# Expert weights through a ring of four 4 MB places instead of eight 2 MB places

**Trace summary.** The page is one execution under the profiler, slowest core; times in us unless marked ns, Lnnn a source line. Parts: engine busy times, 40 slices in busy tenths (PEclk is TensorE's granted clock), DMA queues, the critical chain, the costliest instruction groups (busy, mean ns, idle before and its releaser), DMA issues.

```text
span 1299.2 us, 15403 instructions
## 1 busy us (share of the span) xinstructions
PE 1207.8 (93%) x6185; PEld 616.2 (47%) x6185; DVE 411.1 (32%) x816; ACT 246.7 (19%) x482; POOL 5.6 (0%) x25
## 2 busy tenths in 40 slices
PE   7999999999999999999999999899999988999996
PEld 6889877877843333333333333333333333333332
DVE  7742555546342122222112223111212122121223
ACT  6543444523320000000000001000000001000001
POOL 1000000000000000000000000000000000000000
PEclk9999999999999999999999999999999999999999
DMA  9745332233988999999999999999999999999994
GB/s 308 252 104 201 124 108 88 86 111 148 345 327 347 428 430 429 430 427 430 429 429 429 430 427 428 428 430 428 429 429 430 428 427 431 429 428 429 430 428 181
DMA packets 56491, 450.76 MB, mean 347 GB/s; under 512 B 11588, under 2 KB 12900, under 8 KB 31748
## 3 DMA queue, kind: packets, MB, share of 16 engines
q1 hardware_dynamic: 56084, 448.27, 83.8%
q10 hardware_dynamic: 336, 1.44, 0.3%
HBM read 448.64 MB, written 1.05 MB: 346 GB/s over the span
## 4 chain that ended last, share of the span: by engine, by line
PE 69%; DMA 20%; DVE 8%; ACT 2%; issue 2%; SPq 0%; DVEq 0%; ACTq 0%
PE ps L1727 26%; DMA ring<-in_w_gate_up 16%; PE ps L1771 13%; PE ps L1334 4%; PE ps L1336 4%; PE ps L1335 4%; PE ps L1692 4%; PE ps L1428 3%; DMA extra<-in_w_gate_up 3%; PE ps L1761 1%; DVE early L1231 1%; DVE early L1234 1%; DVE early L1225 1%; DMA ring<-in_w_in 1%; DVE early L1227 1%
## 5 line engine op out<-in xcount | busy, mean ns | idle before, releaser
L1204 DVE TENSOR_TENSOR xs<-ps,xs 128x1024 f32<-128x1024 f32 x66 | 80.7, 1224 | 562.0 <-PE ps L1692 555.1
L1771 PE MATMUL ps<-ring,early 128*64 128x512 f32 x768 | 170.1, 595 | 16.5 <-ACT early L800 16.5
L1727 PE MATMUL ps<-ring,mT 128*64 128x512 f32 x768 | 177.4, 596 | 5.9 <-DMA ring<-in_w_gate_up 5.8
L1727 PE MATMUL ps<-ring,hT 128*64 128x512 f32 x768 | 176.8, 596 | 2.3 <-DMA ring<-in_w_gate_up 2.2
L795 ACT ACTIVATE early<-early 128x512 f32<-128x512 f32 x32 | 20.2, 630 | 549.1 <-DVE early L1225 549.1
L1727 PEld LDWEIGHTS ps<-ring,mT 128*64 128x64 f32 x768 | 54.0, 136 | 117.2 <-issue 115.5
L1771 PEld LDWEIGHTS ps<-ring,early 128*64 128x64 f32 x768 | 53.0, 137 | 117.0 <-issue 95.9
L1727 PEld LDWEIGHTS ps<-ring,hT 128*64 128x64 f32 x768 | 53.4, 136 | 112.4 <-issue 110.5
L1334 PE MATMUL ps<-hT_high,ring_high 128*128 128x256 f32 x288 | 86.9, 302 | 1.2 <-PE ps L1336 0.9
L1336 PE MATMUL ps<-hT_high,ring_low 128*128 128x256 f32 x288 | 82.7, 287 | 0.0
L1335 PE MATMUL ps<-hT_low,ring_high 128*128 128x256 f32 x288 | 82.7, 287 | 0.0
(11 more groups left out here) (295 smaller groups left out, 1290.6 us busy)
## 6 DMA issues: line engine op xcount, KB each, us to landing
ring<-in_w_gate_up SPq DMA_DIRECT2D x96, 2048.0 KB, 29.5
ring<-in_w_down SPq DMA_DIRECT2D x48, 2048.0 KB, 30.8
extra<-in_w_gate_up SPq DMA_DIRECT2D x32, 2048.0 KB, 27.2
extra<-in_w_down SPq DMA_DIRECT2D x16, 2048.0 KB, 30.8
ring<-in_w_in SPq DMA_DIRECT2D x11, 2048.0 KB, 8.7
ring<-in_w_mem_kv SPq DMA_DIRECT2D x2, 2048.0 KB, 10.2
ring<-in_w_out SPq DMA_DIRECT2D x2, 2048.0 KB, 7.9
ring<-in_w_in SPq DMA_DIRECT2D x4, 512.0 KB, 7.2
```

The lines of the kernel that those rows point to most:

```text
L1204: v.tensor_tensor(xs[:, b, :], ps[:, bank:bank + 2, :].rearrange("p h n -> p (h n)"), xs[:, b, :], ALU.add).then_inc(signal, 1)
L1727: i = mm(ps[half, k, :], x_of[:, c, :], places[pos][:, col:col + 512], start=c == 0, stop=c == KC - 1)
L1771: i = mm(ps[half, 5, :], lhs, places[pos][:, 1024 * r + 512 * h:1024 * r + 512 * h + 512], start=s == 0 and r == 0, stop=s == 1 and r == 3)
```

**Timings so far.**

| what | value |
|---|---|
| time, median of 3 runs | 1303.85 us (1303.8 to 1306.36) |
| profiled execution, own time | 1301.51 us |
| its span | 1299.2 us |
| TensorE matmul busy | 1207.8 us (93%) |
| VectorE busy | 411.1 us (32%) |
| ScalarE busy | 246.7 us (19%) |
| DMA moved | 450.76 MB, mean 347 GB/s |
| chain that ended last | PE 69%, DMA 20%, DVE 8%, ACT 2% |
| granted TensorE clock, mean | 0.995 |

**Computes.**

```python
def expert_block(args):
    e, toks = args
    xt = h_pad[toks]
    gu = xt @ w_gate_up[e] + b_gate_up[e]        # 1024 x 2048 weights
    g = jnp.minimum(gu[:, 0::2], SWIGLU_LIMIT)
    u = jnp.clip(gu[:, 1::2], -SWIGLU_LIMIT, SWIGLU_LIMIT)
    act = (u + 1.0) * g * jax.nn.sigmoid(SWIGLU_ALPHA * g)
    return act @ w_down[e] + b_down[e]           # 1024 x 1024 weights
```

**Modification.** The ring has four places of 4 MB. Gate/up of one expert comes in two transfers of 4 MB, with four rows (32 KB) contiguous per partition; the contraction rows of each chunk, the gains and the gather's view of the normed tokens are permuted to match. Down still comes in two transfers of 2 MB, both into one place, with a semaphore for each half. SyncE waits for a whole place.

```diff
--- before.py
+++ after.py
@@ -58,7 +58,7 @@
     LEVELS = T // CAP
     SCALE = HD ** -0.5
     MSCALE = P ** -0.5
-    SLOTS = 8
+    SLOTS = 4
     BLOCKS = 6
     NG_E = NE // GE
     PAIRS = NE // (2 * GE)
@@ -291,7 +291,8 @@
         router_done, route_step, route_exp, sel_table = (sem(n) for n in (
             "router_done", "route_step", "route_exp", "sel_table"))
         pos_done, tables_ready = sem("pos_done"), sem("tables_ready")
-        slot_full = [sem(f"slot_full{i}") for i in range(SLOTS)]
+        gate_up_full = [sem(f"gate_up_full{i}") for i in range(SLOTS)]
+        down_full = [[sem(f"down_full{i}_{s}") for s in range(2)] for i in range(SLOTS)]
         ring_used = sem("ring_used")
         sel_ready, gather_done, xt_ready, sg_ready = (sem(n) for n in (
             "sel_ready", "gather_done", "xt_ready", "sg_ready"))
@@ -362,15 +363,22 @@
         z = ps[0:HD, 0, 0:64].rearrange("p (k c) -> p k c", k=2)
 
 
-        def pair_of(m, s):
-            return m[:, s:s + 2, :].rearrange("p s n -> p (s n)")
-
-        places = ([pair_of(extra, s) for s in (0, 2)] + [pair_of(ring, s) for s in (4, 6, 8, 10)]
-                  + [pair_of(ring, s) for s in (0, 2)])
-
-        def turn_of(level, q, j, s):
-
-            return (BLOCKS * j + s) % SLOTS, 6 * (PAIRS * level + q) + (BLOCKS * j + s) // SLOTS
+        def quad_of(m, s):
+            return m[:, s:s + 4, :].rearrange("p s n -> p (s n)")
+
+        places = [quad_of(extra, 0), quad_of(ring, 4), quad_of(ring, 8), quad_of(ring, 0)]
+
+        def place_of(j, i):
+
+            return (3 * j + i) % SLOTS
+
+        def turn_of(level, q, j, i):
+
+            same = [place_of(jj, ii) for jj in range(2 * GE) for ii in range(3) if (ii == 2) == (i == 2)]
+            mine = [place_of(jj, ii) for jj in range(j + 1) for ii in range(3)
+                    if (ii == 2) == (i == 2) and (jj, ii) <= (j, i)]
+            pos = place_of(j, i)
+            return pos, same.count(pos) * (PAIRS * level + q) + mine.count(pos)
 
         block = ctx.enter_context(nc.Block())
 
@@ -426,8 +434,8 @@
                         for half in range(2):
                             sp.dma_start(pe[:, kv, HD * half:HD * half + HD], pk[0]).then_inc(consts_in, 16)
                     sp.dma_start(bmrow[MT:MT + KC, :], g_ffn[0].rearrange("(c p) -> c p", p=P)).then_inc(consts_in, 16)
-                    sp.dma_start(gains[:, 2, :].rearrange("p (s k) -> p s k", k=2),
-                                 g_ffn[0].rearrange("(s p k) -> p s k", p=P, k=2)).then_inc(late_in, 16)
+                    sp.dma_start(gains[:, 2, :].rearrange("p (s k) -> p s k", k=4),
+                                 g_ffn[0].rearrange("(s p k) -> p s k", p=P, k=4)).then_inc(late_in, 16)
                     sp.dma_start(wrout[:], w_chunks(w_router, 0, 0, NE)).then_inc(late_in, 16)
                     sp.dma_start(brouter[:, 0, :], b_router[0].partition_broadcast(P)).then_inc(late_in, 16)
                 if name == "merge1":
@@ -454,33 +462,32 @@
                     cols = min(n, 280) if i == 2 else n
                     sp.dma_start(wcols(name, n)[:, :, 0:cols], w_rows(w, c0, cols)).then_inc(full, 16)
 
-            def slot_load(j, s, e):
-                if s < KC // 2:
-                    src = w_gate_up[0, bass.ds(e, 1)].rearrange("a (s p k) n -> (a p) s (k n)", p=P, k=2)[:, s, :]
+            def slot_load(j, i, e):
+                pos = place_of(j, i)
+                if i < 2:
+                    src = w_gate_up[0, bass.ds(e, 1)].rearrange("a (s p k) n -> (a p) s (k n)", p=P, k=4)[:, i, :]
+                    sp.dma_start(places[pos], src).then_inc(gate_up_full[pos], 16)
                 else:
-                    src = w_down[0, bass.ds(e, 1)].rearrange("a (s m k) n -> (a m) s (k n)", m=P, k=4)[:, s - KC // 2, :]
-                pos = (BLOCKS * j + s) % SLOTS
-                sp.dma_start(places[pos], src).then_inc(slot_full[pos], 16)
+                    src = w_down[0, bass.ds(e, 1)].rearrange("a (s m k) n -> (a m) s (k n)", m=P, k=4)
+                    for s in range(2):
+                        sp.dma_start(places[pos][:, 4096 * s:4096 * s + 4096], src[:, s, :]).then_inc(down_full[pos][s], 16)
 
 
             sp.wait_ge(heads_done, len(closed))
-            for s in (0, 1):
-                slot_load(0, s, 0)
+            slot_load(0, 0, 0)
             sp.wait_ge(merged_ready, 2 * KC)
-            for s in (4, 5):
-                slot_load(0, s, 0)
-            for half in range(2):
-                sp.wait_ge(out_done, 4 * half + 4)
-                slot_load(0, 2 + half, 0)
-                slot_load(1, half, 1)
+            slot_load(0, 2, 0)
+            sp.wait_ge(out_done, KC)
+            slot_load(0, 1, 0)
+            slot_load(1, 0, 1)
 
             def item(level, q, j, skip=0):
 
-                for s in range(skip, BLOCKS):
-                    sp.wait_ge(ring_used, BLOCKS * (NE * level + 2 * GE * q + j) + s - SLOTS + 1)
-                    slot_load(j, s, 2 * GE * q + j)
-
-            item(0, 0, 1, 2)
+                for i in range(skip, 3):
+                    sp.wait_ge(ring_used, BLOCKS * (NE * level + 2 * GE * q + j - 1) + 2 * i)
+                    slot_load(j, i, 2 * GE * q + j)
+
+            item(0, 0, 1, 1)
             for j in range(2, 2 * GE):
                 item(0, 0, j)
             with sp.Fori(1, PAIRS) as q:
@@ -1672,7 +1679,7 @@
             mm(ps[:, 1, 2 * NE:3 * NE], triU[:, P:T], sel[:, 1, :], start=False, stop=True).then_inc(pos_done, 1)
             keep_warm(3)
 
-            xview = xn[:, :, :].rearrange("p b (s m k) -> p b s k m", m=P, k=2)
+            xview = xn[:, :, :].rearrange("p b (s m k) -> p b s k m", m=P, k=4)
 
             def gather(level, g, quarter, bank=2):
 
@@ -1680,7 +1687,7 @@
                 t.wait_ge(rows_scaled, 2 if quarter < 2 else 4)
                 for c in (2 * quarter, 2 * quarter + 1):
                     for b in range(TB):
-                        i = mm(ps[:, bank, GE * CAP * (c % 2):GE * CAP * (c % 2) + GE * CAP], xview[:, b, quarter, c % 2, :], S[:, b, :],
+                        i = mm(ps[:, bank, GE * CAP * (c % 2):GE * CAP * (c % 2) + GE * CAP], xview[:, b, c // 4, c % 4, :], S[:, b, :],
                                start=b == 0, stop=b == TB - 1)
                 i.then_inc(gather_done, 1)
 
@@ -1717,13 +1724,13 @@
                                    start=False, stop=False)
                     if c % 2 == 0:
                         t.wait_ge(xt_ready, quarters + c // 2 + 1)
-                    pos, turn = turn_of(level, q, j, c // 2)
-                    if c % 2 == 0:
-                        t.wait_ge(slot_full[pos], 16 * turn + 16)
+                    pos, turn = turn_of(level, q, j, c // 4)
+                    if c % 4 == 0:
+                        t.wait_ge(gate_up_full[pos], 16 * turn)
                     for k in range(2):
                         for h in range(2):
                             half = slice(64 * h, 64 * h + 64)
-                            col = 2 * F * (c % 2) + F * h + 512 * k
+                            col = 2 * F * (c % 4) + F * h + 512 * k
                             i = mm(ps[half, k, :], x_of[:, c, :], places[pos][:, col:col + 512],
                                    start=c == 0, stop=c == KC - 1)
                     if c % 2 == 1:
@@ -1762,13 +1769,13 @@
                 i.then_inc(actT_done, 1)
                 t.wait_ge(actT_copied, n + 1)
                 for s in range(2):
-                    pos, turn = turn_of(level, q, j, KC // 2 + s)
-                    t.wait_ge(slot_full[pos], 16 * turn + 16)
+                    pos, turn = turn_of(level, q, j, 2)
+                    t.wait_ge(down_full[pos][s], 16 * turn)
                     for r in range(4):
                         lhs = actT[:, P * r + 64 * s:P * r + 64 * s + 64]
                         for h in range(2):
                             half = slice(64 * h, 64 * h + 64)
-                            i = mm(ps[half, 5, :], lhs, places[pos][:, 1024 * r + 512 * h:1024 * r + 512 * h + 512],
+                            i = mm(ps[half, 5, :], lhs, places[pos][:, 4096 * s + 1024 * r + 512 * h:4096 * s + 1024 * r + 512 * h + 512],
                                    start=s == 0 and r == 0, stop=s == 1 and r == 3)
                     i.then_inc(ring_used, 1)
 
```

**Estimate beforehand.** With DMA always busy in the expert stage, perfect transfers could gain 10 us at most. From 1303.9 us, 8.4 us of later restart and landing gave 1312.3; less 3.5 us for long rows, 1308.8 us, range 1299 to 1315.

**After the run.** The edit hardly moved the run time (+0.34%).

| | kernel before | changed kernel |
|---|---|---|
| median of 20 runs | 1304.45 us | 1307.86 us |
| lowest to highest | 1299.34 to 1308.36 us | 1306.17 to 1311.07 us |
| profiled execution, own time | 1301.51 us | 1311.07 us |
| its span | 1299.2 us | 1308.8 us |
| granted TensorE clock, mean | 0.995 | 0.991 |

The ratio is 1.0034, with a 95% interval of 1.0022 to 1.0046: 4.4 us slower (2.9 to 6.0). In what follows, times come from these medians and ratios, and the traces are used for stretches inside one execution.

The account below looks back on a forecast made before the run.

Parts of the forecast that it names:

- Both terms of the forecast: Whole kernel: a loss of 8.4 us from later restart and landing, against a gain of 3.5 us from long rows.
- The stage is nearly level between the DMA engines and TensorE: Expert stage: DMA always busy at 429 GB/s, 29.3 us per expert; TensorE waits for weights only 8.0 + 2.1 us.
- A restart 3.5 us later, since a place is free only when both halves are: Down product of expert 0: first half frees at 394.3, both at 397.8, so the stream restarts 3.5 us later.
- The last expert goes on 4.9 us later, since it waits for 4 MB: Last expert, chunk 4: also needs chunks 6 and 7 landed, one 2 MB time, 4.9 us, later.
- A later landing in the last expert is paid in full: Last expert: everything behind the later landing is unchanged work, so its 4.9 us count whole.
- The two add up: Restart and landing together: the sum is 8.4 us, 1303.9 becomes 1312.3.
- The loads released later by the output projection find slack: Front of the kernel: 4 MB released later cost nothing, since the ring fills again before 390.
- Long rows bring 0 to 9 us, taken as 3.5: Gate/up rows of 32 KB: 0 to 1% more rate over 877 us from 396 to 1273, taken as 3.5 us.
- The 2% more rate: Strongest way to end faster: gate/up rate up 2%, 11.7 us against a loss of 8.4, ending at 1300.6; faster had chance 0.22.
- I count nothing: Gather: reads xn at stride 4 instead of 2, with no cost counted.

**Why the prediction came true, and which step of it did not.**

The changed kernel takes 1307.86 us, where 1304.45 was the time before: 4.4 us slower by the ratio (2.9 to 6.0). The forecast was 1308.8 us, 4.9 us slower. In what follows the stream is the flow of expert weights through the ring, a place is the part of the ring that is freed and loaded again as one, and a chunk is one of the eight contraction steps of the gate/up product. The main cause is the size of a place in the ring: four places of 4 MB with the old 16 KB rows and the old gather are 7.3 us slower (4.7 to 9.9), where the whole change is 4.4. The long rows give part of that back. Both terms of the forecast were somewhat too large, a loss of 8.4 us and a gain of 3.5, and the errors partly cancel.

- **The stage is nearly level between the DMA engines and TensorE.** This held. In the kernel before with nothing changed but that TensorE waits for 4 MB, chunk 4 was held by a transfer at 775.65 us and again 16 experts later, at 1248.32: the stream delivers one expert in 29.5 us, where the forecast took 29.3 from 429 GB/s. TensorE without waits for weights needs about 28.3 us for one: in the same kernel chunk 4 of the last two experts started at 1248.32 and 1277.58, 29.26 us apart with 0.92 us of waiting. So TensorE catches up by little more than 1 us per expert, after which the stream sets the end. The first wait for a transfer comes at 914 us in the kernel before and at 719 us in the changed one.
- **A restart 3.5 us later, since a place is free only when both halves are.** This held. The ring is full during the first expert, and the stream restarts when its down product frees a place. In the trace that load leaves 3.70 us into the down product before and 7.13 us into it after, 3.4 us later. Freeing places of 4 MB as a whole, with old rows and with each half waited for by itself, made the kernel 3.1 us slower (0.7 to 5.7).
- **The last expert goes on 4.9 us later, since it waits for 4 MB.** The size held: the kernel before, with nothing changed but that it waits for 4 MB, was 4.3 us slower (1.6 to 6.9), and its stretch from the restart to chunk 4 of the last expert grew from 873.6 to 878.8 us. The reading of it as a matter of the last expert did not hold. "A later landing in the last expert is paid in full" is true only where every expert ahead is held in the same way. With the second gate/up transfer split into two halves in every eighth expert, the last among them, so that chunk 4 needs only 2 MB there, the changed kernel came to 1307.1 us, some 0.8 us less and not 4.9: the last expert no longer waited, but TensorE reached it as late as ever. The wait that can be seen in one expert, 1.42 us here, is the most that a change to that expert can give.
- **The two add up.** 3.1 and 4.3 us, each measured by itself, make 7.4; both together, in 4 MB places with the old rows, were measured at 7.3 us. The intervals are some microseconds wide, so agreement to 0.1 us is luck; that the two add up is borne out by the traces, where the first cost lies ahead of the restart and the second behind it (from the restart to the end of the span 904.8 us before, 905.2 with places freed as a whole, 909.6 with the wait for 4 MB).
- **The loads released later by the output projection find slack.** This held, with less slack than was forecast. The DMA engines are idle at 340 to 350 us in the changed kernel (share 0.01), and yet the whole ring is issued by 388.2 us. It is not full before 390, as the forecast had it: the engines are still busy at 390 to 400 us (share 0.88) and run out of work only at about 399 (share 0.37 at 398 to 400, 0.00 at 400 to 402), some 3 us ahead of the restart at 401.83.
- **Long rows bring 0 to 9 us, taken as 3.5.** The size was about right, though no row stood behind the 3.5. One 2 MB piece takes 4.922 us where four kernels with 16 KB rows show 4.936 to 4.938, which is 2.7 us over 178 pieces (3.8 us when counted to the expert before the last). By the ratios, the place alone costs 7.3 us and the whole change 4.4, so long rows and gather together bring 2.9 us. The 2% more rate with which the kernel would have ended faster did not come: over 800 us the rate went from 429 to 430 GB/s. Long rows were not run without the large places, so their share stands on the trace. The Trainium skill, "DMA: Bandwidth & Descriptors", section "Where 436 GB/s comes from", puts the limit of the ports into on-chip memory at 435 GB/s. By that figure, as an estimate, the 429 GB/s of before left 1.4% at the most, and the trace does not contradict it: 430 over 800 us, and no more, with rows twice as long. The same section has transfers from device memory held to about 358 GB/s on its side; the traces of both kernels show 429 and 430, and the measurement decides.
- **"I count nothing" for the gather.** This step had no reason behind it, and that the price is near nothing was luck. The gather reads its weights at a stride of four floats instead of two, and each weight load went from 196 to 331 ns. The price in time is small all the same: with the permuted rows alone the kernel moved by 0.3 us (-1.7 to 2.1). Each gather inside an expert stands ahead of a wait for the activation, and that wait fell from 25.6 to 17.8 us in total, about the 32 x 0.25 us by which the gathers grew. Only the first four gather groups of expert 0 have no such wait behind them, and they delay the restart: from the last load of the output projection to the end of the first down product it is about 1 us more (352.73 to 401.62, 48.9 us, where the kernel with 4 MB places, old rows and the old gather has 348.32 to 396.23, 47.9 us). The Trainium skill, "SBUF — State Buffer", section "Door 1: The DMA port swizzle", says that memory lines are 16 bytes long and that an access pattern needs at least two hits in each for full speed. A stride of two floats has two, a stride of four has one, and the trace agrees with that: slower weight loads at the second only. The same note counts a stride of four floats as free; the 331 ns against 196 say otherwise, and the measurement decides.

What an attempt at repair showed: with the landing split in every eighth expert and the first load after the restart split as well, the kernel took 1306.4 us, only 0.7 us less than with the split landing, which the scatter doesn't separate from nothing. The two halves were through before TensorE had freed the next whole place, and the DMA engines ran short again (share 0.66 at 410 to 412 us). So a head start at one place is lost in part at the next, which comes free as late as ever. The best of the kernels with permuted rows was the one that kept eight places of 2 MB, at 1303.85 us.

What stays open is the long rows with halves freed and waited for everywhere, which a transfer of 4 MB doesn't allow, and the exact price of the gather, which lies within the scatter of the runs.

**What to carry to other kernels.**

Where a stream of weights runs all the time and compute is close behind it, the size of a transfer is also the unit in which places come free and data is released to compute. Here 2 MB more cost 3.1 us by the first, about the time in which compute frees them (3.4 us), and 4.3 us by the second, about the time in which they land (4.9 us), each once per kernel and not once per transfer. Against that stood a gain of 0.3% in rate, from 429 GB/s with rows of 16 KB that already kept the DMA engines busy all the time.

Undoing a delay in the last item alone doesn't tell what the delay costs when every item has it. Change it in all of them, or the item ahead hides the effect.

**What the runs showed of the hardware.**

- Rows of 32 KB per partition go as single packets (8193 fewer packets of 8 KB and over), and 2 MB of them take 4.922 us against 4.937 us for rows of 16 KB, as means over some 175 pieces.
- A 128x128 float32 weight load takes 196 ns at a stride of two floats and 331 ns at a stride of four, and the matmuls behind it 379 and 398 ns (medians; the ends of matmuls are modelled).
- Single executions differ by some microseconds ahead of the restart. The down product of expert 0, which is 7.09 us long in the kernel before, took 9.76 us in the kernel with 4 MB places freed as a whole and landing in halves, and 10.01 us in the kernel before that waits for 4 MB; their granted clock at 390 to 400 us is 0.68 and 0.66, and in the first it is 0.50 at 390 to 395, the lower of the two levels (1.2 GHz). In the kernel before with the permuted rows alone it took 8.78 us, in a stretch with a mean granted clock of 0.83 (window 390 to 400 us):

```profile
390.00:400.00 10.00, 9.89 (x38) 3.19 (x40) 0.00 (x0) 0.66 (x2) 0.00 (x0) 0.83 0.37 129
```

That is nearly as much as the effects studied here, and the reason why they were read from many runs and from stretches counted from the restart.
